# Order of work in three places of a two-layer hybrid encoder: cross-attention's scores, the tails' squares, the heads' token sums

## The diff under test

Nothing is computed in another way; instructions change places in three parts of the program.

*Cross-attention.* PE makes the scores of tile 2 ahead of the loop, and in the loop turn n stands ahead of the scores of n+3. DVE's row minimum no longer waits for the turn.

```diff
                 banks_read(A, B)
+                x_scores(2)
                 for n in range(NCH + 1):
                     x_turn(n)
-                    if n + 2 <= NCH:
-                        x_scores(n + 2)
+                    if n + 3 <= NCH:
+                        x_scores(n + 3)
                     x_values(n)
...
                     x_probs(n)
                     if n + 2 <= NCH:
-                        full(("x.T", n))
                         x_rows(n + 2)
```

```diff
-                units(mix, mix + 2)
+                units(mix, mix + 1)
                 squares_sum(0, 0)
-                units(mix + 2, mix + 5)
+                units(mix + 1, mix + 4)
                 squares_sum(0, 1)
-                units(mix + 5, mix + HEAD)
+                units(mix + 4, mix + HEAD)
...
-                units(UNITS, UNITS + (0 if last else 2))
+                units(UNITS, UNITS + (0 if last else 1))
                 squares_sum(3, 0)
-                units(UNITS + 2, UNITS + (2 if last else 5))
+                units(UNITS + 1, UNITS + (1 if last else 4))
                 squares_sum(3, 1)
-                units(UNITS + 5, UNITS + (5 if last else HEAD))
+                units(UNITS + 4, UNITS + (4 if last else HEAD))
```

```diff
-                    tokens_hi(fi)
+                    tokens_hi(fi, slice(0, 2))
                     hi_half(fi, 0, 0)
+                    tokens_hi(fi, slice(2, 4))
                     hi_half(fi, 1, 0)
...
+                def hidden_made(fi, t, h):
                     up = full(("u", fi, t, h))
                     freed(("g", fi, t, h))
                     v.scalar_tensor_tensor(out=hf[:, half(h)], in0=sil[t % 2][:, half(h)], scalar=0.5,
                                            in1=up[:, 0:HT], op0=ALU.mult, op1=ALU.mult)\
                         .then_inc(uses[("u", fi, t, h)][0].free.sem, 1)
+
+                def hidden_half(fi, t, h):
+                    hidden_made(fi, t, h)
                     hidden_half_lo(t, h)
...
                     inc(v.tensor_tensor(raw[T2], y_[1][1], raw[T1], ALU.add), tx_made)
+                    between()
                     inc(v.tensor_tensor(raw[T3], y_[0][1], y_[1][1], ALU.subtract), tx_made)
...
-                    tokens_made(fi)
-                    hidden_half(fi, 0, 0)
+                    tokens_made(fi, lambda: hidden_made(fi, 0, 0))
+                    hidden_half_lo(0, 0)
                     tokens_lo(fi)
```

More of the change, by code:

```diff
@@ L1242, in hi_half, with tokens_hi @@
                     inc(f(hs[t % 4][0][:, half(h)], hf[:, half(h)], ACT.Copy), h_hi_done)
-                def tokens_hi(fi):
-                    for n, t in enumerate(TOKENS):
+                def tokens_hi(fi, which):
+                    for n, t in [*enumerate(TOKENS)][which]:
                         act.wait_ge(tx_made.sem, tx_made.value(l, 4 * fi + n + 1))
@@ L1802, in both @@
                     return t.rearrange("p (a n) -> p a n", a=2)
-                def hidden_half(fi, t, h):
+                def hidden_made(fi, t, h):
                     up = full(("u", fi, t, h))
@@ L1817, in hidden_half_lo, with tokens_made @@
                          h_ready)
-                def tokens_made(fi):
+                def tokens_made(fi, between):
                     if fi:
```

## The computation

```
x = LN0(ALPHA*x + 0.5 * swiglu_1(x))
x = LN1(ALPHA*x + mixer(x))          # attention, retention, mLSTM, RG-LRU heads
x = LN2(ALPHA*x + cross_attention(x, mem))
x = LN3(ALPHA*x + 0.5 * swiglu_2(x))

swiglu(x) = (silu(x @ w_gate) * (x @ w_up)) @ w_down        # 1024 -> 2816 -> 1024
cross_attention: q = x @ w_q;  s = q . mem_k / 8  (4 heads, 256 keys)
                 p = softmax(s);  o = p . mem_v;  o @ w_o
```

## Baseline

| | us |
|---|---|
| median of 3 runs | 2518.11 |
| lowest, highest | 2517.82, 2521.23 |
| profiled execution | 2516.95 |
| its span, first to last instruction | 2515.1 |
| PE busy | 2379.9 (95%) |
| DVE busy | 1716.2 (68%) |
| Pool busy | 1432.3 (57%) |
| ACT busy | 924.8 (37%) |

### Profiler output for the unedited kernel

One profiled execution on the slowest core, in us unless ns is written; L12 is line 12 of the kernel. 1 busy time (PEld: TensorE's weight loads), 2 busy tenths in 40 slices (PEclk: granted clock), 3 DMA queues, 4 the chain that ended last, 5 costly groups with the idle time before them and its releaser, 6 DMA issues. The chain is left out here.

```text
span 2515.1 us, 49662 instructions
## 1 busy us (share of the span) xinstructions
PE 2379.9 (95%) x17586; PEld 2296.4 (91%) x17586; DVE 1716.2 (68%) x2577; ACT 924.8 (37%) x1766; POOL 1432.3 (57%) x1589
## 2 busy tenths in 40 slices
PE   7999999999987899999999999999999879999997
PEld 7999999989777799999999999999887768999997
DVE  6777766564657777777468777566556577777775
ACT  3333324332325633333343333244233266333324
POOL 4666666644249366556837556757341683756564
PEclk9999999989999999999999999999899999999999
DMA  5222222212113022222212222312121220232221
GB/s 187 92 94 100 84 95 80 68 60 76 64 55 97 20 85 93 87 88 101 92 47 101 85 83 100 100 58 85 51 97 35 72 99 1 102 100 84 85 90 55
DMA packets 61114, 204.10 MB, mean 81 GB/s; under 512 B 6808, under 2 KB 13976, under 8 KB 60312
## 3 DMA queue, kind: packets, MB, share of 16 engines
q1 hardware_dynamic: 52288, 184.83, 21.9%
q10 hardware_dynamic: 8664, 17.17, 2.0%
HBM read 195.66 MB, written 7.88 MB: 81 GB/s over the span
## 5 line engine op out<-in xcount | busy, mean ns | idle before, releaser
L2541 POOL TENSOR_TENSOR w<-w_raw,w 128x256 fp32r<-128x256 f32 x360 | 320.3, 915 | 303.8 <-DVE w_0f L1857 268.9
L2524 POOL TENSOR_TENSOR w<-w_raw,w 128x256 fp32r<-128x256 f32 x556 | 479.5, 892 | 11.6
L2517 POOL TENSOR_SCALAR w<-w_raw 128x1024 fp32r<-128x1024 f32 x139 | 150.9, 1085 | 292.4 <-issue 288.0
L499 PE MATMUL pairD<-h_hi,w 128*128 128x288 f32 x1536 | 278.9, 298 | 16.3 <-DVE kw L2287 6.3
L499 PEld LDWEIGHTS pairD<-h_hi,w 128*128 128x128 f32 x1536 | 231.0, 191 | 19.2 <-issue 8.4
L678 PE MATMUL pairB<-tq,w 128*128 128x288 f32 x1728 | 247.4, 295 | 0.0
L1923 DVE TENSOR_TENSOR y<-y,pairD 128x576 f32<-128x576 f32 x256 | 191.9, 750 | 77.8 <-PE pairD L499 76.2
L678 PEld LDWEIGHTS pairB<-tq,w 128*128 128x128 f32 x1728 | 235.9, 188 | 0.0
L2541 POOL TENSOR_TENSOR e<-w_raw,e 128x256 fp32r<-128x256 f32 x72 | 67.6, 961 | 254.1 <-ACT e L1260 254.1
L499 PE MATMUL pairD<-h_hi,d 128*128 128x288 f32 x1152 | 206.1, 295 | 1.2 <-DVE y L1923 1.2
L508 PE MATMUL pairD<-x_hi,w 128*128 128x288 f32 x832 | 175.6, 302 | 24.7 <-DVE w L1764 12.3
(11 more groups left out here) (414 smaller groups left out, 6238.5 us busy)
## 6 DMA issues: line engine op xcount, KB each, us to landing
w_raw<-in_stream SPq DMA_DIRECT2D x348, 512.0 KB, 3.5
out_ak<-pa ACTq DMA_DIRECT2D x2, 1152.0 KB, 4.1
out_y<-y SPq DMA_DIRECT2D x8, 288.0 KB, 2.2
mem_raw<-in_mem ACTq DMA_DIRECT2D x2, 1024.0 KB, 4.8
cst<-in_consts ACTq DMA_DIRECT2D x1, 1740.0 KB, 9.3
tb_dram<-in_rel ACTq DMA_DIRECT2D x2, 768.0 KB
y<-in_x ACTq DMA_DIRECT2D x2, 576.0 KB, 7.0
y<-in_x ACTq DMA_DIRECT2D x1, 1152.0 KB, 11.2
```

Source lines behind the costliest of these rows:

```text
L499: ins.append(mm(out[0:m, half, 0:n], wt, mv_[:, c:c + n], start=(start and i == 0), stop=(stop and i == 2)))
L2517: pool.tensor_scalar(hi, w_raw[:, j], 1.0, 0.0, ALU.mult, ALU.add).then_inc(unit_hi, 1)
L2524: i_ = pool.tensor_tensor(lo[:, b], w_raw[:, j, b], hi[:, b].bitcast(F32), ALU.subtract)
L2541: i_ = pool.tensor_tensor(lo[:, c], src[:, c], hi[:, c].bitcast(F32), ALU.subtract)
```

## A guess before measuring

The prediction took PE, with its waits for DVE and Pool, to bound the kernel. Cross-attention 13.0, tails 11.4 and heads 4.4 sum to 28.8 us, taking the median of 2518.11 to 2489.3 us; range 2481 to 2502.

## Measured

New time over old: 0.9879, so faster.

The changed kernel took 2489.35 us (median of 4 runs, 2486.83 to 2491.93), the kernel before 2518.45 us beside it (4 runs, 2517.82 to 2521.23): ratio 0.9879, 95% interval [0.9864, 0.9894]. The forecast was 2489. The profiled executions took 2516.95 and 2486.83 us, 30.1 us apart. The sum was right; two of its three terms were not, and their errors cancelled in part, which was luck.

The account below looks back on a forecast made before the run.

Parts of the forecast that it names:

- What is late next is DVE itself: ... so 4.9 us a tile: Cross-attention: DVE's minimum, gaps and 3.41 us scaling set 4.9 us a tile instead of 7.2; 13.0 us gained in all.
- The forecast's own upper bound: Cross-attention: with the shortest scalings DVE no longer limits, and ACT's copies and exponentials end the gain near 9 us a layer.
- Rival (b): Cross-attention: Pool holds DVE, each scaling takes 1.126 us, gain 3 us a layer, time 2496, up to 2501; chance 0.12.
- Covered, barely: Cross-attention: cached keys for the last tile's scores land at 808.6 to 809.2, just before PE needs them.
- Cover behind the stage: After cross-attention: Pool's idle time before the next norm's squares shrinks from 17.31 to 11 us and still holds.
- That leaves 3.9; Pool still splits beside DVE there, so I take 3.6, twice: Tails of the first feed-forward block, both layers: moving one weight unit gains 3.6 us each, 7.2 together.
- the 4.2: Layer 0's tail before layer 1: moving one weight unit gains 4.2 us, its whole difference from layer 1's last tail.
- rival (c): Tails give only 3 to 5 us instead of 11.4, limited by DVE or layer 1's start: 2495 to 2498; chance 0.13.
- The control: Layer 1's last tail, without weight units: 39.15 us to the second sums, against 43.36 in layer 0's same tail.
- Heads: Feed-forward heads: the product ahead of token sums 3 and 4 gains 2.4 us in second blocks, 2.0 in layer 0's first.
- Start of layer 1: PE's 3.33 us wait there is the loop's way back, not Pool's split, so it moves with the tail; 4 us hang on it.
- rival (e): Cross-attention: scores wait for cached keys and delay PE; gains eaten at 21 us of landing, 2526 at 25; chance 0.03.

Follow-up runs that it names:

- e4: The whole change run again with no edit, for a second profile: 2487.64 us, ratio 0.987 to the kernel before.
- e1: Only the cross-attention part of the change, put on the kernel before: 2501.92 us, ratio 0.9922 to the kernel before.
- e6: The whole change, with Pool's six weight units of the next head waiting until cross-attention's last probabilities are scaled: 2514.57 us, ratio 0.9976 to the kernel before.
- e3: Only the heads' part of the change (product ahead of token sums 3 and 4), on the kernel before: 2515.18 us, ratio 0.9983.
- e9: The whole change, with Pool's last two splits of layer 0 waiting for the fifth piece of the next head's input: 2488.86 us, ratio 0.9867.
- e8: The whole change plus matmuls of no use in PE's waits of self-attention, seven and then eight more: 2481.61 us, ratio 0.9846 to the kernel before.

## Looking back

### Why the prediction held, and where it did not

**Cross-attention: mechanism right, the step "What is late next is DVE itself: ... so 4.9 us a tile" wrong.** S2 stands ahead of T0 and PE's wait for probabilities went (0.7 us left, forecast 6). But I priced every group of scalings with 3.41 us, the row "under a Pool that is splitting weights", and did not look at which part of Pool's split lay in it. It was the high copy, which a DVE that runs without pauses meets only at the last tile, or also at tile 1 where the tie of e4 goes that way; the others take 2.56 us, and a tile 4.1 in place of 4.9. The term was 13.0 and is 18.1 in the rows, 19.7 in e1. The forecast's own upper bound ("the copies and exponentials of ScalarE (ACT) end the gain near 9 us" a layer) is near what came, 9.0 and 9.1, though the scalings are not the shortest; with the shortest, in e6, it is 9.3. Rival (b), Pool holding DVE for 1.126 us a scaling, did not occur, though Pool does slow DVE (e6).

The Trainium skill, "SBUF — State Buffer", section on who interferes with whom, lets only the second of two instructions wait, for the whole of the first, and says that a reduction never contends. The trace agrees: a scaling costs what of Pool stands beside it (1.14, 2.56 or 2.8 to 3.5 us for four), and the minimum, which here reads a bank of scores, took 1.21 to 1.23 us with and without Pool.

**S4 and the cached keys: barely not covered.** The forecast said "Covered, barely"; PE waited 0.82 and 0.73 us. It cost little, since V1 and T2 behind it were held by copies anyhow.

**Cover behind the stage: right.** Pool was to be idle 11 us ahead of the squares. It was 7.8, and no wait came of it.

**Tails: Pool's wait gone as forecast, the step "That leaves 3.9; Pool still splits beside DVE there, so I take 3.6, twice" and the 4.2 beside it too large.** The wait for Pool goes in all three, with the slow clock behind it (up to the next wait each tail gained 4.2 to 4.4 us). Then PE meets DVE's additions, as a part of rival (c) said: 0.61 us in each tail, and in the first blocks 1.95 where it was 1.76 and 1.94 where it was 1.48. In layer 1 the slow clock moved behind that wait and took 1.1 us more. What was left is 3.5, 2.8 and 1.9, 8.3 in place of 11.4. The control that I used, the last tail, has no units beside DVE's additions; it told what a tail costs without Pool, and not what the next wait is while Pool splits beside DVE. The tail from its start to the second sums is 1237.01 − 1196.99 = 40.0 us, not the control's 39.15.

**Heads: right** (4.4 forecast; 4.3 in e3, 5.3 in the rows). The low half came at 35.80 for a forecast of 36.1.

**Start of layer 1: right.** It moved with the tail, and e9 shows that Pool's split is not its cause. The wait of 3.6 us is labelled "issue" once Pool is away. The Trainium skill, "Runtime: NRT & Kernel Launch", instruction fetch mechanics, has an engine stop at a taken branch, where the code at its target is not at hand, until that is fetched; the trace agrees with that in that the start moves with PE's own arrival. That it is the fetch, and not another cost of the loop's way back, no run here separates.

**The sum** was 28.8, and the rows give 18.1 + 8.3 + 5.3 = 31.7 against 30.1 between the two profiled executions and 29.1 between the medians. That it came out so near is in part luck: the terms were off by 5.1, −3.1 and 0.9. What is left over between rows and executions, 1.6 us, I have not traced in full: self-attention took 2.5 and 2.4 us more in the later execution, with unchanged code, and the tie of e4 cost only the earlier one its 1.05 us ahead of T0 (layer 0). In rival (e), which did not occur, the landing time that eats the gain should be 28.8 / 2 + 4.5 = 18.9 us and not 21; nothing else hangs on it.

### What to carry to other kernels

Price a step by the row that it will stand beside, not by the one beside which it stood: here two engines of which one slows the other fell into step once both ran without pauses, and the long case all but vanished. When a wait is taken away, look for the next wait in the very stage, since a control without the neighbouring work doesn't show it. And where PE idles a little in many places, count the slow clock behind each idle place as part of its price; and size what fills a wait, since what is longer than the wait delays PE by the rest (3.56 us in a wait of 2.0).

### What the runs showed of the hardware

Executions of one program differ by up to 12 us here (e6: 2507.67 us with a mean clock of 0.983, 2519.82 with 0.976). Between the two profiled executions of the change the clock loss makes 1.8 of 6.1 us; the rest comes with a tie between DVE and Pool that goes one way or the other (e4). Of two instructions that began together one took its usual time (0.74 us on DVE, 1.05 on Pool) and the other 0.6 to 0.9 us longer. The Trainium skill, "TensorE: Matmul & The Clock Gate", part 1, has the clock follow PE's own activity; e8 agrees, where matmuls of no use in the waits took a stretch from 0.79 to 1.00. What I had not expected: this stretch was slow though PE was busy for 35.66 of its 40 us, among them short matmuls over four rows, and filling the waits alone was enough.
